# A ring of eight weight tiles, an earlier w_out and an output projection by token blocks in a hybrid GDN/RWKV-7/MoE block

## What was changed

- Tiles: the six fixed places give way to eight, used in turn as a ring (`slot_at`, `tile`); tile p of expert e has the number 6e + p and place (6e + p) mod 8. One semaphore, `tiles_used`, counts what TensorE has used. The first four tiles are issued when the branch has ended (`pj_ready` 8), four more after the output projection (`pj_ready` 12). To make room, the router's tables and the expert's small buffers move together, and bias rows and the final norm's weights go into what is no longer used of the constants.
- `w_out` (panels 4 and 5) is loaded with the two panels of `proj_b`, into scratch memory. Its halves 8 and 9 are split after halves 4 and 5 of `proj_b`, before 6 and 7 (`HALVES`). ScalarE copies halves 4 and 5 ahead of the squares of the group norm, where they stood behind them; GpSimd takes three halves instead of two ahead of the group norm's inverse.
- The output projection goes by token blocks: both column panels of block 0, then block 1, with the transposes and router logits of block 0 in between.
- At the end the last scatter, the additions, the final scaling and the stores go by halves of 512 columns, and a Sqrt on a spare element stands ahead of the last additions on ScalarE.

The diff, cut to its core:

```diff
-        high2 = [arena_r[:, 2048 * r:2048 * (r + 1)].rearrange("p (k c) -> p k c", k=KT) for r in (1, 2, 9)]
-        highw = [arena_r[:, a:a + 4096].rearrange("p (k c) -> p k c", k=KT) for a in (8192, 2048)]
+        high2 = [arena_r[:, 2048 * r:2048 * (r + 1)].rearrange("p (k c) -> p k c", k=KT) for r in (1, 2, 9, 4)]
+        highw = [r.rearrange("p (k c) -> p k c", k=KT) for r in (scr_r[:, 8192:12288], ring_r[:, 0:4096])]
+        out_w, out_w_r = ([r[:, a:a + 4096].rearrange("p (k c) -> p k c", k=KT) for a in (0, 4096)] for r in (scr, scr_r))
...
-        h2T = W3[1]
+        h2T = W3[7]
+        TB = R[3][:, 288:928]
...
+        gT = lora.rearrange("p c s -> p (c s)")[0:32, 0:256]
+        bdn = cst[0:32, K_M4 + P:K_M4 + P + 1024]
+        brow_at = (64, 96)
+        brow = [cst[a:a + 1, K_M4 + P:K_M4 + P + 1024] for a in brow_at]
+        nfb = cst[:, K_M4 + P + 1024:K_M4 + P + 2048]
...
-        def gu_slot(s):
-            return ring[:, s * 4096:(s + 1) * 4096] if s < 3 else scr[:, 0:4096]
-        def dn_slot(h):
-            return scr[:, (h + 1) * 4096:(h + 2) * 4096].rearrange("p (j c) -> p j c", j=4)
-        late_slot, late_sem, late_in = (None, None, 2, 1, 0, 2), (None, None, 2, 3, 0, 2), (None, None, 8, 8, 14, 9)
+        glu, sgm = R[6][:, 1024:1536], R[6][:, 1536:2048]
+        act_h, lin = R[3][:, 1024:1536], R[3][:, 1536:2048]
+        actT = lora.rearrange("p c s -> p (c s)").rearrange("p (c s) -> p c s", c=4)
+        slot_at = ((ring, 4096), (ring, 8192), (arena, 8192), (arena, 2048), (scr, 0), (scr, 4096), (scr, 8192), (ring, 0))
+        def tile(w, p):
+            t = (6 * w + p) % 8
+            r, a = slot_at[t]
+            return S(f"slot_in{t}"), r[:, a:a + 4096], 16 * ((6 * w + p) // 8 + 1)
+        late = {2: (panel[2], panel_r[2], 2, 8), 3: (panel[1], panel_r[1], 2, 9), 4: (out_w[0], out_w_r[0], 3, 8), 5: (out_w[1], out_w_r[1], 0, 14)}
+        HALVES = (4, 5, 8, 9, 6, 7, 10, 11)
+        def late_high(hp):
+            return high2[hp - 4] if hp < 8 else highw[hp // 2 - 4][:, :, T * (hp % 2):T * (hp % 2 + 1)]
+        def late_low(*hps):
+            return S("low_ready"), 30 + max(HALVES.index(hp) + 1 for hp in hps)
...
-            def gate_up(it, e, s):
-                sp.wait_ge(S("gu_used"), 4 * it + (s + 1))
-                load(gu_slot(s), w_gu[:, bass.ds(e, 1), 4096 * s:4096 * (s + 1)].rearrange("p e x -> p (e x)"), f"gu_in{s}")
-            def down(it, e, h):
-                sp.wait_ge(S("dn_used"), 2 * it + (h + 1))
-                load(dn_slot(h).rearrange("p j c -> p (j c)"), w_dn[:, bass.ds(e, 1), h, :].rearrange("p e x -> p (e x)"), f"dn_in{h}")
+            def weights(it, e, w, p):
+                if p < 4:
+                    src = w_gu[:, bass.ds(e, 1), 4096 * p:4096 * (p + 1)].rearrange("p e x -> p (e x)")
+                else:
+                    src = w_dn[:, bass.ds(e, 1), p - 4, :].rearrange("p e x -> p (e x)")
+                arrived, slot, _ = tile(w, p)
+                sp.wait_ge(S("tiles_used"), 6 * it + p + 1)
+                sp.dma_start(slot, src).then_inc(arrived, 16)
...
-                load(panel[late_slot[q]], w_proj[q // 2][:, :, PANEL * (q % 2):PANEL * (q % 2 + 1)], f"panel_in{late_sem[q]}")
+                load(late[q][0], w_proj[q // 2][:, :, PANEL * (q % 2):PANEL * (q % 2 + 1)], f"panel_in{late[q][2]}")
             sp.wait_ge(S("rot_ready"), 2)
             late_panel(2)
+            late_panel(4)
             sp.wait_ge(*fill_done(9))
             load_fill(11)
             sp.wait_ge(S("gg_ready"), 4)
+            sp.wait_ge(S("panel_in2"), 16 * 8)
             late_panel(3)
+            late_panel(5)
             load(x[:, :, :], A["x"].rearrange("b (c p) d -> p (b c) d", p=P), "x_in0")
-            gate_up(0, 0, 3)
-            for h in range(2):
-                down(0, 0, h)
-            for q in (4, 5):
-                sp.wait_ge(S("pj_ready"), 2 * q - 4)
-                late_panel(q)
             sp.wait_ge(S("pj_ready"), 8)
             load(rt_w, A["router_w"].rearrange("l (p k) e -> p (l k) e", k=KT), "rt_in")
             load(rt_b, A["router_b"].rearrange("l e -> (l e)").rearrange("(a e) -> a e", a=1).partition_broadcast(P).rearrange("p a e -> p (a e)"), "rt_in")
             load(nfk, A["norm_ffn"].rearrange("l (p k) -> p (l k)", k=KT), "rt_in")
-            gate_up(0, 0, 1)
-            sp.wait_ge(S("pj_ready"), 10)
             load(bdn, A["b_down"].rearrange("l e c -> (l e) c"), "moe_rows_in")
             load(nfb, A["norm_final"].rearrange("(a d) -> a d", a=1).partition_broadcast(P).rearrange("p a d -> p (a d)"), "moe_rows_in")
+            for p in range(4):
+                weights(0, 0, 0, p)
             biases(0, 0)
-            gate_up(0, 0, 0)
             sp.wait_ge(S("pj_ready"), 12)
-            gate_up(0, 0, 2)
-            def expert(it, e):
-                for s in range(4):
-                    gate_up(it, e, s)
-                biases(it, e)
-                for h in range(2):
-                    down(it, e, h)
-            with sp.Fori(1, NE) as e:
-                expert(e, e)
+            for p in (4, 5):
+                weights(0, 0, 0, p)
+            for p in range(2):
+                weights(1, 1, 1, p)
+            def rest(it, e, w, p0=0):
+                for p in range(p0, 6):
+                    weights(it, e, w, p)
+                    if p == 3:
+                        biases(it, e)
+            rest(1, 1, 1, 2)
+            for w in (2, 3):
+                rest(w, w, w)
+            with sp.Fori(1, NE // 4) as i:
+                for w in range(4):
+                    rest(4 * i + w, 4 * i + w, w)
             sp.wait_ge(S("passes_known"), 1)
             n = sp.value_load(passes[0:1, 0:1], min_val=1, max_val=T // slots)
             with sp.If(n > 1):
                 with sp.Fori(1, n) as b:
-                    with sp.Fori(0, NE) as e:
-                        expert(NE * b + e, e)
-            for c in range(NT):
-                sp.wait_ge(S("y_ready"), c + 1)
-                load(A["out"].rearrange("b (c p) d -> p (b c) d", p=P)[:, c, :], R[1][:, D * c:D * (c + 1)], "out_done")
-            sp.wait_ge(S("out_done"), 16 * NT)
+                    with sp.Fori(0, NE // 4) as i:
+                        for w in range(4):
+                            rest(NE * b + 4 * i + w, 4 * i + w, w)
+            for q in range(2 * NT):
+                sp.wait_ge(S("y_ready"), q + 1)
+                c, d = q // 2, slice(512 * (q % 2), 512 * (q % 2) + 512)
+                load(A["out"].rearrange("b (c p) d -> p (b c) d", p=P)[:, c, d], R[7][:, 512 * q:512 * (q + 1)], "out_done")
+            sp.wait_ge(S("out_done"), 16 * 2 * NT)
...
-            for name, v in (("gu_used", 4), ("dn_used", 2), ("brow_used", 1)):
+            for name, v in (("tiles_used", 8), ("brow_used", 1)):
...
-            for n in range(2):
-                pe.wait_ge(S("low_ready"), 26 + 10 + 2 * n)
-                wh, wl = highw[n], panel_r[late_slot[4 + n]]
-                for c in range(NT):
-                    for k in range(KT):
-                        if n == 0 and c == 0 and k % 2 == 0:
-                            pe.wait_ge(S("input_low"), 8 + k // 2 + 1)
-                        out, w = ps[:, 2 * n + c, :], slice(P * c, P * (c + 1))
-                        mm(out, mgh[:, k, w], wh[:, k, :], start=k == 0, stop=False)
-                        mm(out, mgh[:, k, w], wl[:, k, :], start=False, stop=False)
-                        ins = mm(out, mgl[:, k, w], wh[:, k, :], start=False, stop=k == KT - 1)
-                    ins.then_inc(S("pj_ready"), 1)
-            for c in range(NT):
+            def out_projection(c, n):
+                if c == 0:
+                    pe.wait_ge(*late_low(8 + 2 * n, 9 + 2 * n))
+                wh, wl = highw[n], late[4 + n][1]
+                for k in range(KT):
+                    if n == 0 and c == 0 and k % 2 == 0:
+                        pe.wait_ge(S("input_low"), 8 + k // 2 + 1)
+                    out, w = ps[:, 2 * n + c, :], slice(P * c, P * (c + 1))
+                    mm(out, mgh[:, k, w], wh[:, k, :], start=k == 0, stop=False)
+                    mm(out, mgh[:, k, w], wl[:, k, :], start=False, stop=False)
+                    ins = mm(out, mgl[:, k, w], wh[:, k, :], start=False, stop=k == KT - 1)
+                ins.then_inc(S("pj_ready"), 1)
+            def transposed(c):
                 pe.wait_ge(S("h2_ready"), c + 1)
                 for k in range(KT):
                     ins = tr(ps[:, 4 + k // 2, 256 * (k % 2) + P * c:256 * (k % 2) + P * (c + 1)], H2[:, c, P * k:P * (k + 1)], ident)
-                    if c and k % 2:
+                    if k % 2:
                         ins.then_inc(S("h2T_ready"), 1)
+            def logits(c):
+                pe.wait_ge(S("x1_ready"), 2 * c + 2)
+                for k in range(KT):
+                    pe.wait_ge(S("h2T_copied"), 4 * c + k // 2 + 1)
```

(173 more changed lines are left out.)

5 lines of the change are left out of this document (1 added, 4 removed).

## The computation

```python
h = rmsnorm(x, norm_mix);  p = h @ w_in
yA = gated_deltanet(p);    yB = rwkv7(p)
merged = sigmoid(gA) * (yA @ proj_a) + sigmoid(gB) * (yB @ proj_b)
x = x + merged @ w_out
h = rmsnorm(x, norm_ffn)
top_val, top_idx = top_k(h @ router_w + router_b, 4)      # of 32 experts
gate = softmax(top_val)
# for each expert e and the tokens that chose it:
gu = h @ w_gate_up[e] + b_gate_up[e]                      # 1024 x 2048
glu, lin = min(gu[::2], 7), clip(gu[1::2], -7, 7)
y_e = (glu * sigmoid(1.702 * glu) * (lin + 1)) @ w_down[e] + b_down[e]   # 1024 x 1024
x = x + sum_e gate_e * y_e
out = rmsnorm(x, norm_final)
```

## The kernel as it stood

| | before |
|---|---|
| median of 3 runs | 1508.04 us (1505.71 to 1510.99) |
| profiled execution, its own time | 1505.29 us |
| its span in the trace | 1503.5 us |
| TensorE busy | 1426.8 us (95%) |
| VectorE, ScalarE, GpSimd busy | 500.3, 301.9, 181.5 us |
| chain that ended last | PE 50%, DMA 43%, DVE 4% |
| read from HBM | 459.88 MB, 307 GB/s over the span |

### Profiler output for the unedited kernel

The page is one execution under the profiler, slowest core; times in us unless marked ns, Lnnn a source line. Parts: engine busy times, 40 slices in busy tenths (PEclk is TensorE's granted clock), DMA queues, the critical chain, the costliest instruction groups (busy, mean ns, idle before and its releaser), DMA issues.

```text
span 1503.5 us, 23079 instructions
## 1 busy us (share of the span) xinstructions
PE 1426.8 (95%) x9884; PEld 813.7 (54%) x9884; DVE 500.3 (33%) x942; ACT 301.9 (20%) x482; POOL 181.5 (12%) x60
## 2 busy tenths in 40 slices
PE   9999999999999899999999998999999999999996
PEld 8999899998987763333333333333333333333332
DVE  3782327583706442222222221312222213112222
ACT  5775554441213221001001000100010001000001
POOL 4676530000004500000000000000000000000000
PEclk9999999999999999999999999999999999999999
DMA  7654430301048529999999999999999999999992
GB/s 240 197 165 144 130 95 3 113 3 57 3 138 326 202 106 415 427 427 428 427 428 428 427 428 428 426 428 429 426 429 428 427 428 428 427 428 428 427 428 116
DMA packets 78030, 461.84 MB, mean 307 GB/s; under 512 B 5425, under 2 KB 47921, under 8 KB 53266
## 3 DMA queue, kind: packets, MB, share of 16 engines
q1 hardware_dynamic: 77970, 460.95, 75.3%
HBM read 459.88 MB, written 1.05 MB: 307 GB/s over the span
## 4 chain that ended last, share of the span: by engine, by line
PE 50%; DMA 43%; DVE 4%; issue 1%; ACT 1%; POOL 0%; POOLq 0%; SPq 0%; DVEq 0%
DMA scr<-in_w_gate_up 43%; PE ps L957 13%; PE ps L647 5%; PE ps L459 4%; PE ps L460 4%; PE ps L461 4%; PE ps L987 3%; PE ps L586 2%; PE ps L594 2%; PE ps L964 1%; DVE scr L1576 1%; PE ps L444 1%; PE ps L486 1%; PE ps L932 1%; DVE arena L1765 0%
## 5 line engine op out<-in xcount | busy, mean ns | idle before, releaser
L957 PE MATMUL ps<-ring,arena 128*64 128x512 f32 x1536 | 344.0, 595 | 10.4 <-DMA ring<-in_w_gate_up 10.2
L957 PEld LDWEIGHTS ps<-ring,arena 128*64 128x64 f32 x1536 | 106.7, 137 | 230.9 <-issue 195.5
L987 PE MATMUL ps<-scr,arena 128*64 128x512 f32 x1024 | 226.8, 595 | 0.0
L1324 ACT ACTIVATE arena<-arena 128x512 f32<-128x512 f32 x32 | 20.2, 630 | 869.6 <-DVE arena L1759 869.6
L1759 DVE TENSOR_SCALAR arena<-ps 128x512 f32<-128x512 f32 x32 | 22.1, 692 | 442.3 <-PE ps L964 442.3
L987 PEld LDWEIGHTS ps<-scr,arena 128*64 128x64 f32 x1024 | 70.7, 137 | 152.2 <-issue 127.9
L957 PE MATMUL ps<-scr,arena 128*64 128x512 f32 x512 | 116.6, 597 | 31.3 <-DMA scr<-in_w_gate_up 31.3
L459 PE MATMUL ps<-scr_r 128*128 128x256 f32 x448 | 129.8, 290 | 1.2 <-DVE scr_r L1363 1.2
L1811 POOL TENSOR_TENSOR ring_r<-ring,scr_r 128x2048 fp32r<-128x2048 f32 x26 | 120.1, 4624 | 64.6 <-ACT scr_r L1044 64.4
L460 PE MATMUL ps<-scr_r 128*128 128x256 f32 x448 | 126.7, 283 | 0.0
L461 PE MATMUL ps<-scr_r,ring_r 128*128 128x256 f32 x448 | 126.6, 283 | 0.0
(11 more groups left out here) (373 smaller groups left out, 1605.1 us busy)
## 6 DMA issues: line engine op xcount, KB each, us to landing
ring<-in_w_gate_up SPq DMA_DIRECT2D x96, 2048.0 KB, 24.1
scr<-in_w_down SPq DMA_DIRECT2D x64, 2048.0 KB, 20.9
scr<-in_w_gate_up SPq DMA_DIRECT2D x32, 2048.0 KB, 25.9
ring<-in_w_in SPq DMA_DIRECT2D x37, 1024.0 KB, 5.3
ring<-in_proj_a SPq DMA_DIRECT2D x4, 1024.0 KB, 5.2
ring<-in_proj_b SPq DMA_DIRECT2D x2, 2048.0 KB, 8.5
ring<-in_w_out SPq DMA_DIRECT2D x2, 2048.0 KB, 11.5
cst<-in_consts SPq DMA_DIRECT2D x1, 1168.0 KB, 12.8
```

The source lines that it names most:

```text
L957: ins = mm(ps[s, 4 + n % 2, :], xgT[:, par_, k, 64 * q:64 * q + 64], gu_slot(k // 2)[:, 2048 * (k % 2) + 512 * n:2048 * (k % 2) + 512 * (n ...
L987: ins = mm(ps[64 * n:64 * n + 64, 6, :], actT[:, j, 64 * h:64 * h + 64], dn_slot(h)[:, j, 512 * n:512 * (n + 1)], start=h == 0 and j == 0, ...
```

## Expected

From the first expert on, the stream of expert weights at 428 GB/s was taken as the bound. 9.8 + 4.3 + 1 - 2 + 1.3 = 14.4 us off 1508.0 us gives 1493.6 us, 1487 to 1502 us in 8 of 10 cases.

## Measured

The kernel now needs 0.6% less time.

| | before | after |
|---|---|---|
| median | 1505.87 us (5 runs) | 1498.47 us (1496.95 to 1499.93, 5 runs) |
| ratio to before | | 0.994, 95% interval 0.9923 to 0.9958 |
| span of the profiled execution | 1503.5 us | 1495.4 us |

The change makes the kernel 0.6% faster by the ratio of all runs (the two medians alone differ by 7.4 us, 0.5%). The forecast was 14.4 us less; the spans of the two profiled executions differ by 8.1 us.

A forecast was written before the change was run, and what follows sets the result against it.

The forecast's parts named there:

- the start of the first expert: Stretch before the expert stream: 4.3 us from w_out split earlier, 1 us from token blocks, less 2 us: 3.3 us net.
- the end: After the last scatter: the 1.28 us table load leaves the last store's way, halves add little more; 1.3 us gained.
- eight tiles ahead instead of six: Expert weights: the eight-slot ring prefetches eight tiles in nearly idle DMA time, all landing before the first expert near 550 us.
- the price of the two tiles: Expert weight stream: two tiles fewer, 4.2 MB at 428 GB/s, save 9.8 us.
- the wait for GpSimd: Output projection: its 4.3 us wait for GpSimd's split of w_out goes, so the first expert starts that much earlier.
- the token blocks: Output projection stretch: transposes and logits by token block take another 1 us off.
- The 2 us taken back: Ahead of the group-norm inverse: GpSimd's three halves instead of two and ScalarE's squares behind two copies cost 2 us.
- The rival named as the strongest, a slower stream: Expert stream with more tiles outstanding, in other SBUF regions, runs at 418 GB/s: 22 us longer, 1515 us; slower kernel 0.07.

## Looking back

### Why the prediction was right in its range and wrong in its sum

The forecast was 1493.6 us, 14.4 us less than before, within 1487 to 1502 us; measured were 1498.47 us, ratio 0.994 (0.9923 to 0.9958), 7.4 us between the medians and 8.1 us between the two traces. Direction and bottleneck (the stream of expert weights) were right; the gain forecast was nearly twice the one that came. The range held, but it was wide, and its reasons didn't include the two side effects that are told below. Of the missing 6.3 us between 14.4 and 8.1, the stream accounts for 5.7 us and the start of the first expert for 1.3 us, while the end gave 0.7 us more than forecast.

**The main cause of the gain: eight tiles ahead instead of six.** Take VectorE's first clamp of each expert's values as a mark. Between the two traces, the stretch from the first expert's clamp to the last one's went from 908.10 to 903.97 us. With the tile counter set back to six the changed kernel needs 911.81 us for it, so the two tiles bring 7.84 us. This was argued rightly: prefetch takes place where the DMA engines were idle (14 GB/s from 540 to 560 us before, 319 GB/s after), and a stream that is DMA-bound ends earlier by what it need no longer carry.

**The step that failed: the price of the two tiles as the only change to the stream.** 9.8 us were forecast there and 4.13 us came. What the runs add up to is

| part of the first-to-last-clamp stretch | us | from |
|---|---|---|
| two more tiles ahead, nothing in their way | -9.44 | 902.37 (two sets of bias rows) - 911.81 (six tiles) |
| down tiles held behind the bias rows at the start | +1.60 | 903.97 (after) - 902.37 |
| bias rows moved from partition 0 to 64 and 96 | +3.71 | 903.97 (after) - 900.26 (rows back on partition 0) |
| sum | -4.13 | 903.97 - 908.10 |

The worth of the two tiles was right to 0.4 us. Two side effects took back more than half of it. Each row of the table is a difference of single traces, and two traces of kernels with the same transfers had stretches 0.14 us apart.

The larger one is the place of the bias rows. The prediction took the stream's pace from the mean DMA rate, 428 GB/s, and passed over the line of the diff that moves two 4 KB rows. But experts did not follow one another at that rate: an expert's 12.58 MB at 427.5 GB/s are 29.43 us, and the traces have 29.74 us before and 29.87 us after. Moving the rows alone changes the pace by just this difference, in both kernels: to partition 0 in the kernel after, 29.74 us; to partitions 64 and 96 in the kernel before, 29.88 us. With the rows loaded once and never again the pace is 29.42 us. The mean rate could not show it: it reads 427 or 428 GB/s in all of these runs.

The numbers of the traces explain the first 0.32 us. Each row is one packet of 4 KB, so it can't be shared out over 16 DMA engines. An engine's even share of an expert is 12.58 MB / 16 = 786 KB; if one engine also carries both rows, 8.2 KB, it has 1.04% more, and 29.42 us become 29.73 us, where 29.74 us were measured with the rows on partition 0. TensorE waits until all sixteen parts of a tile are counted, so the engine that lags sets the pace for TensorE. The end of the stream shows this engine. In the kernel after with its rows back on partition 0, the DMA share, a mean over 16 engines, stands at 0.06 for six microseconds, which is one engine of sixteen:

```profile
core 0: us, PE busy (x) PEld busy (x) DVE busy (x) ACT busy (x) POOL busy (x), PEclk, DMA share, GB/s
1463.00:1469.00 6.00, 5.86 (x32) 2.70 (x28) 2.87 (x4) 2.12 (x3) 0.00 (x0) 1.00 0.06 27
```

With the rows loaded once, nothing is left to move after the stream:

```profile
1461.00:1470.00 9.00, 7.63 (x34) 2.21 (x32) 1.79 (x3) 0.00 (x0) 0.00 (x0) 1.00 0.00 0
```

The times at which the sixteen parts of the last tile are counted say the same. With the rows on partition 0, fifteen parts land from 1460.63 to 1462.72 us and the last at 1470.57 us, 9.4 us behind the eighth; the rows of 31 experts at 26.7 GB/s, a sixteenth of the rate, are an estimated 9.5 us. The kernel before has the same picture (fifteen by 1475.43 us, the last at 1482.72 us), and with the rows loaded once all sixteen land within 2.2 us. The other engines run ahead meanwhile, and this is why the mean rate hides the lag: from 1000 to 1297.4 us, ten paces, the kernel before moved 127.19 MB, while ten experts with their rows are 125.9 MB. The Trainium skill, page "DMA: Bandwidth & Descriptors", section "Why a DMA increments its semaphore by 16 and not by 1", says that the lowest-numbered engines are used for a transfer that can't be spread over all of them; a lag that adds up over 31 experts on one engine agrees, though no trace here gives that engine's number.

The further 0.13 us on partitions 64 and 96 are measured, but their mechanism isn't shown. What the trace of the kernel after does show is a second engine behind the others. Its DMA share after the stream is that of two engines and then of one:

```profile
1465.00:1470.00 5.00, 3.76 (x18) 1.06 (x16) 0.00 (x0) 0.00 (x0) 0.00 (x0) 1.00 0.12 48
...
1472.00:1476.00 4.00, 3.65 (x25) 2.77 (x24) 3.58 (x6) 2.12 (x3) 0.00 (x0) 1.00 0.07 29
```

Fourteen parts of its last tile land by 1465.03 us, the other two at 1471.18 and 1476.74 us; the kernel before with its rows moved to 64 and 96 has two late parts as well (1484.07 and 1489.36 us, the others by 1478.12 us). The same page's section "The descriptor swizzle" has engine 0 write partitions 0 to 3 and 32 to 35 of a transfer over all 128 partitions, and engine 8 write 64 to 67 and 96 to 99. If the rows' engine writes where another engine's share lies, both could be slowed; that is a guess, and no run here separates it from other reasons.

The smaller side effect comes from the order of the SyncE queue. With eight tiles ahead only two gate-up tiles of the second expert are left to load when its bias rows stand next in the queue. They wait for the first expert's bias matmul, at 568 us, and the down tiles behind them wait along although their slots are free; the rate falls to 257 GB/s from 565 to 570 us. A second set of bias rows lifts it to 424 GB/s and shortens the stretch by 1.60 us. The prediction said that all eight tiles would be loaded in time, which they were, and didn't ask what stands in the queue behind them. Putting the rows behind the down tiles instead closed the hole, but then TensorE waited for the rows themselves, 29.5 us in all: ratio 0.9961 (0.9947 to 0.9975) to the kernel before, where the second set of rows has 0.9908 (0.989 to 0.9926).

**The start of the first expert: undersized, and the gain partly hidden.** The forecast was 3.3 us net (4.3 for the wait for GpSimd, 1 for the token blocks, less 2 for the new order of the splits). The first clamp came 1.97 us earlier. But the trace of the kernel after is 3.51 us late already where the first `proj_b` panel is issued (447.69 against 444.18 us), and nothing ahead of that was changed. The six other runs with the changed front half had 444.38 to 447.51 us there, and the kernel before with its bias rows moved 447.71 us, so this part varies from execution to execution and isn't the change's. TensorE's granted clock differs there: 0.83 from 10 to 20 us and 0.94 from 400 to 430 us in the kernel after, 1.00 in both in the kernel before. From the panel's issue to the first clamp the changed kernel needs 120.46 us, and the six others with its front half 120.19 to 123.10 us; the kernel before needs 125.94 us, and with its bias rows moved 124.82 us. So the front half gained some 2 to 6 us, and 5.5 us in the two traces compared. The two parts of this are seen separately. From the issue of the router's weights, at the end of the branch, to the first clamp it takes 61.53 us instead of 68.76 us, 7.2 us less, where 5.3 us were forecast (4.3 and 1). From the panel's issue to the end of the branch it takes 58.93 instead of 57.18 us, 1.75 us more, where 2 us were forecast.

**The 2 us taken back: near in size by luck, wrong in reason.** The prediction laid them to a third half of 256 columns that GpSimd splits ahead of the group norm's inverse, and to ScalarE's squares behind two copies. GpSimd's third half cost nearly nothing: it ended at 472.46 us, and GpSimd's next step then still waited 0.3 us for VectorE. What costs, as far as the trace shows, is the fourth, which now runs beside VectorE's group-norm chain:

```profile
473.55 4.55 POOL L1893 TENSOR_TENSOR scr_r<-scr,scr_r 128x2048 fp32r<-128x2048 f32 x1
475.31 0.87 DVE L1662 SCALAR_TENSOR_TENSOR arena<-arena,par,ps 128x256 f32<-128x256 f32 x2 [1.47 <-PE ps L887]
476.22 2.43 DVE L1667 TENSOR_TENSOR arena<-arena 128x512 f32<-128x512 f32 x1
478.58 0.86 DVE L1662 SCALAR_TENSOR_TENSOR arena<-arena,par,ps 128x256 f32<-128x256 f32 x2
479.47 0.69 DVE L1667 TENSOR_TENSOR arena<-arena 128x512 f32<-128x512 f32 x1
```

VectorE's addition of two SBUF tensors (L1667) takes 2.43 us while GpSimd's subtraction runs, and ends 0.55 us after it; the next one takes 0.69 us. The 1.74 us between them are close to the 1.75 us by which the way to the end of the branch grew. They can't be all of it in every run: in the six others the addition takes 2.16 to 2.44 us, while the way takes 58.66 to 60.41 us, 1.5 to 3.2 us more than before. No run took the fourth half away, so this cause is argued and not shown. The Trainium skill, page "SBUF — State Buffer", section "Who interferes with whom", says that a VectorE instruction with two inputs in SBUF contends with a GpSimd instruction that reads SBUF; these rows agree.

**The end: right in kind, somewhat more than forecast.** 1.3 us were forecast for ScalarE's table load and the work by halves; from the last clamp to the end it takes 23.28 us instead of 25.28 us, 2.0 us less.

**The rival named as the strongest, a slower stream, was right in kind.** It was priced from 418 GB/s between 560 and 580 us, 22 us; what came was 0.13 us an expert, and it came from two small rows, not from the number of tiles outstanding or their places: with eight tiles in their new places and only the rows put back on partition 0, the pace is that of the kernel before.

### What to carry to other kernels

In a DMA-bound loop take the pace from the distance of two like instructions of neighbouring rounds, not from the mean DMA rate, and look at every small transfer that the loop repeats: here two 4 KB rows cost 0.32 to 0.45 us of 29.42 us. When a ring is made deeper, go through the in-order queue once more and see what wait now stands ahead of loads whose slots are free. Price a prefetched tile by tile size over rate, but only where the engines were idle, and count what the freed memory moves elsewhere.

### What the hardware showed that was not expected

- The destination partition of a small load matters: the same two 4 KB rows slow the stream from 29.42 to 29.74 us an expert on partition 0 and to 29.87 us on partitions 64 and 96, while the mean DMA rate reads 427 to 428 GB/s throughout.
- At the end of the stream one DMA engine of sixteen lands its part 7.3 to 7.9 us after the others with the rows on partition 0. With the rows on partitions 64 and 96 two engines are late, the later one by 11.2 to 11.7 us. With the rows loaded once, none is.
- A contiguous 4 KB row written as 16 pieces of 256 B in the access pattern still went as one packet (201 packets under 8 KB in 60 us, as before the edit).
- A VectorE addition that else takes 0.69 us took 2.43 us beside a GpSimd subtraction, both on SBUF operands.
